# Reordering the opening of a two-block transformer kernel: tables ahead of the tokens, products that nobody reads, a modulation block ahead of the sum of squares

**Profiler page.** One profiled execution on the slowest core, in us unless ns is written; L12 is line 12 of the kernel. 1 busy time (PEld: TensorE's weight loads), 2 busy tenths in 40 slices (PEclk: granted clock), 3 DMA queues, 4 the chain that ended last, 5 costly groups with the idle time before them and its releaser, 6 DMA issues.

```text
span 1220.5 us, 23419 instructions
## 1 busy us (share of the span) xinstructions
PE 1154.5 (95%) x10175; PEld 798.8 (65%) x10175; DVE 552.0 (45%) x1125; ACT 337.6 (28%) x775; POOL 128.1 (10%) x177
## 2 busy tenths in 40 slices
PE   5999988788899999999999999999999989999997
PEld 2434867677788888888888887667687643333322
DVE  4499444445647999981223722563162130000001
ACT  4336244454413221101102102444420032111102
POOL 0002554444001001210000000000000010000000
PEclk9999999999999999999999999999999989999999
DMA  9981000000366444333543133111345459999993
GB/s 392 397 337 51 2 21 22 13 12 21 107 242 276 146 171 164 124 140 137 190 167 136 74 138 139 70 70 70 146 189 195 165 212 413 423 421 420 420 423 139
DMA packets 28262, 225.57 MB, mean 185 GB/s; under 512 B 3520, under 2 KB 5696, under 8 KB 7808
## 3 DMA queue, kind: packets, MB, share of 16 engines
q1 hardware_dynamic: 27616, 222.17, 46.6%
q0 software_dynamic: 400, 1.58, 0.4%
q10 hardware_dynamic: 144, 0.31, 0.1%
HBM read 220.91 MB, written 1.05 MB: 182 GB/s over the span
## 4 chain that ended last, share of the span: by engine, by line
PE 86%; DVE 6%; issue 3%; ACT 3%; POOL 1%; DMA 1%; SPq 0%; DVEq 0%; ACTq 0%
PE ps L844 35%; PE ps L1582 9%; PE ps L1339 6%; PE ps L1418 5%; PE ps L1630 5%; PE ps L976 5%; PE ps L1592 2%; PE ps L1470 2%; PE ps L978 2%; PE ps L876 1%; PE ps L1559 1%; DVE mem L2177 1%; PE ps L1095 1%; PE ps L1355 1%; PE ps L1455 1%
## 5 line engine op out<-in xcount | busy, mean ns | idle before, releaser
L844 PE MATMUL ps<-mem 128*128 128x256 f32 (+2 forms) x1952 | 475.7, 400 | 1.6 <-DVE mem L2594 1.0
L844 PEld LDWEIGHTS ps<-mem 128*128 128x128 f32 x1952 | 365.3, 189 | 103.3 <-issue 35.7
L2450 DVE SCALAR_TENSOR_TENSOR mem<-ps,mem 128x189 f32<-128x189 f32 (+2 forms) x352 | 148.2, 431 | 12.2 <-ACT mem L1914 1.4
L976 PE MATMUL ps<-mem 64*64 64x64 f32 (+1 forms) x2176 | 96.4, 233 | 18.3 <-issue 5.8
L1582 PE MATMUL ps<-mem 128*34 128x512 f32 x512 | 112.6, 593 | 0.0
L978 PE MATMUL ps<-mem 64*64 64x64 f32 (+1 forms) x2176 | 96.5, 234 | 7.2 <-issue 7.2
L976 PEld LDWEIGHTS ps<-mem 64*64 64x64 f32 x2176 | 82.7, 134 | 30.0 <-issue 10.6
L1694 ACT ACTIVATE mem<-ps 128x512 f32<-128x512 f32 (+4 forms) x110 | 68.5, 640 | 97.7 <-PE ps L978 69.7
L978 PEld LDWEIGHTS ps<-mem 64*64 64x64 f32 x2176 | 82.6, 134 | 11.1 <-issue 10.9
L1582 PEld LDWEIGHTS ps<-mem 128*34 128x34 f32 x512 | 29.6, 112 | 80.0 <-issue 79.8
L1339 PE MATMUL ps<-mem 128*128 128x256 f32 x352 | 76.6, 378 | 0.0
(11 more groups left out here) (320 smaller groups left out, 1234.7 us busy)
## 6 DMA issues: line engine op xcount, KB each, us to landing
mem<-experts SPq DMA_DIRECT2D x96, 1024.0 KB, 14.2
mem<-weights SPq DMA_DIRECT2D x42, 2048.0 KB, 8.4
mem<-late_ada SPq DMA_DIRECT2D x16, 1024.0 KB, 5.6
mem<-weights SPq DMA_DIRECT2D x3, 1536.0 KB, 6.5
mem<-weights SPq DMA_DIRECT2D x8, 512.0 KB, 4.1
mem<-tokens SPq DMA_DIRECT2D x1, 2048.0 KB, 8.0
mem<-mem SPq DMA_DIRECT2D x32, 64.0 KB, 2.1
mem<-consts SPq DMA_DIRECT2D x1, 1519.0 KB, 17.6
```

The source lines that it names most:

```text
L844: last = mm(bank(j % banks)[:, 0:nn], w[:, kc, c * P:(c + 1) * P], rr(kc), start=kc == 0, stop=kc == KD - 1)
L976: mm(out[hp, 0, j], lhs[hp, 0, j], rhs[hp, 0, j], start=True, stop=True)
L2450: n(stt(out=o, in0=src[:, r0 + dy:r1 + dy, c0 + dx:c1 + dx], scalar=prm("ffn_conv", tap * 2 * NG + j), in1=o, op0=ALU.mult, op1=ALU.add))
```

**Timings so far.**

| what | value |
|---|---|
| time, median of 3 runs | 1217.41 us (1214.72 to 1219.2) |
| profiled execution's own time | 1222.33 us |
| its span in the profile | 1220.5 us |
| TensorE busy over the span | 1154.5 us (95%) |
| tokens, issue to landing | 1.18 us + 8.0 us |
| constant tables, first columns, 129 KB: landing | at about 9.6 us |
| ScalarE's square root of the norm | 0.60 us, from 18.05 us |
| ScalarE's copy of modulation rows out of PSUM | 0.60 us, the first from 20.59 us |
| DMA over the first 60 us | 395 GB/s mean, hardly a pause until 47 us |

**Task.**

```python
mod_x = jax.nn.silu(c) @ ada_w[l] + ada_b[l]
mod_c = jax.nn.silu(c_ctx) @ ada_w[l] + ada_b[l]
sh1, sc1, g1, sh2, sc2, g2 = [m[:, None, :] for m in jnp.split(mod_x, 6, axis=-1)]
...
h = modulate(rms_norm(x, norm1_g[l]), sh1, sc1)
hc = modulate(rms_norm(ctx, norm1_g[l]), sh1c, sc1c)
...
u = h @ w_in
uc = hc @ w_in[:, FOURIER_W:]
```

**Change tried.** The constant tables are issued ahead of the tokens instead of behind them. After the condition's 8 products TensorE runs six 128x256 products into a bank that nobody reads (`BUSY_BEFORE_MOD`), then modulation block 0, and only then the norm's sum. ScalarE copies the modulation rows of block 0 between its squares and the square root, where before it copied the condition rows; it copies the condition rows after the root. TensorE waits for those copies ahead of the first projection, which writes the same banks.

```diff
             sp.dma_start(cond, dram["cond"]).then_inc(S("cond_in"), 16)
-            sp.dma_start(tokens, dram["tokens"]).then_inc(S("tokens_in"), 16)
             first = CONST["headones"][0]
             sp.dma_start(consts[:, 0:first], dram["consts"][:, 0:first]).then_inc(S("tables_in"), 16)
+            sp.dma_start(tokens, dram["tokens"]).then_inc(S("tokens_in"), 16)
...
             last.then_inc(S("mod_turned"), 1)
+            for _ in range(BUSY_BEFORE_MOD):
+                mm(bank(3)[:, 0:2 * P], ident, consts[:, 0:2 * P], start=True, stop=True)
+            early_mod(0)
             pe.wait_ge(*prepared("squares_added", KD - 1))
             mm(bank(7), cst("ones"), squares[:, 0, :], start=True, stop=True).then_inc(S("norm_sums"), 1)
-            pe.wait_ge(S("cond_act"), 1)
-            early_mod(0)
             turn_mod(0)
             early_mod(1)
             have_block(pe, FIRST_IN)
+            pe.wait_ge(S("cond_act"), 3)
             first_projection(0)
...
                 if name == "norm1":
-                    act.wait_ge(S("mod_turned"), COND_TURNED)
-                    for b0 in range(2):
-                        A(cond_rows[:, b0 * 512:(b0 + 1) * 512], bank(b0), ACT.Copy).then_inc(S("cond_act"), 1)
+                    keep_mod_rows(0)
                 act.wait_ge(S("norm_sums"), NORMS[name][0] + 1)
                 A(rt[:, 0:n], bank(b)[:, 0:n], ACT.Sqrt, scale=1.0 / width, bias=eps).then_inc(S("norm_roots"), 1)
+
+            def keep_mod_rows(n):
+
+                act.wait_ge(S("mod_rows"), n + 1)
+                if n >= 2:
+                    act.wait_ge(S("mod_turned"), COND_TURNED + n - 1)
+                A(mod_rows[:, n % 2, :], bank(4 + n % 2), ACT.Copy).then_inc(S("mod_rows_kept"), 1)
...
             norm("norm1", tokens, squares, KD, TB, 7, root, EPS)
+            act.wait_ge(S("mod_turned"), COND_TURNED)
+            for b0 in range(2):
+                A(cond_rows[:, b0 * 512:(b0 + 1) * 512], bank(b0), ACT.Copy).then_inc(S("cond_act"), 1)
             for n in range(N_ADA):
-                act.wait_ge(S("mod_rows"), n + 1)
-                if n >= 2:
-                    act.wait_ge(S("mod_turned"), COND_TURNED + n - 1)
-                A(mod_rows[:, n % 2, :], bank(4 + n % 2), ACT.Copy).then_inc(S("mod_rows_kept"), 1)
+                if n >= 1:
+                    keep_mod_rows(n)
```

More of the change, by code:

```diff
@@ L71 @@
 RAW_IN = 3
-BUSY_BEFORE_TOP, BUSY_BESIDE_TOP = 1, 5
+BUSY_BEFORE_MOD, BUSY_BEFORE_TOP, BUSY_BESIDE_TOP = 6, 1, 5
 BLOCK_PIECES = 4
```

**After the run.** The kernel needs nearly the same time, 0.49% more.

The changed kernel takes 1223.16 us (median of 5 runs, 1222.29 to 1225.19) against 1217.41 us before (1214.72 to 1219.2): ratio 1.0049, 95% interval 1.003 to 1.0067 (below, too, the interval stands behind the ratio). It is slower by 5.75 us, and its opening shows why.

A forecast was written before the change was run, and what follows sets the result against it. The prediction took the first projection's start, 24.31 us, to bound the opening. Root and reciprocal end as before, near 22.1; 0.3 us won at the modulation's columns, start 0.2 us earlier: 1217.2 us, range 1214.0 to 1220.5.

The forecast's parts named there:

- the tokens "0.3 us later": Opening loads: tables come some 6 us earlier, tokens 0.3 us later, so sums of squares end at about 16.2, not 15.89.
- block 0 landing "near 14.3 us": Opening loads: weights of modulation block 0 land near 14.3 us, counted back at 421 GB/s.
- running at the full clock: Modulation block 0 on TensorE: takes about 1.9 us at the full clock, to 16.2 us.
- count back from block 2: Weight loads: from block 2 landing at about 23.0 us, block 1 lands near 19.3 and block 0 near 14.3 us.
- the prediction's sum: Ahead of the norm's root: block 0 done at 16.2, then copy 0.60 and table load 1.28, to 18.1 us.
- only a shift of that start reaches the end: First projection, starting at 24.31 us: TensorE hardly pauses afterwards, 11.69 us busy in 11.80, so only its start matters.
- The hazard named on the slower side: Opening: block 0 lands or runs 2 us later than counted, holding up copy, table load, root and reciprocal: 1219.4 us.
- The upper bound: Projection start: block 2's weights keep their queue place, landing at about 23.0 us, so at most 1.3 us gained, 0.1%.

**Why the prediction was wrong.**

The prediction was 1217.2 us, no measurable change, within 1214.0 to 1220.5; the kernel took 1223.16.

**The main cause.** The change lengthens the opening, up to where TensorE works without a break, by 6.05 us in the trace; the medians differ by 5.75 us. Of the 6.05 us, 3.43 are a later start of the projection, and 2.62 are its first step and the small products behind it at half the clock: 5.79 us up to the second step in place of 3.17. The start is late because the norm's root is, by 3.87 us (0.44 us come back, since the modulation's columns no longer come last). The root now waits for modulation block 0: its weights land at 16.64 us in place of 14.4, TensorE takes 3.25 us over it, mostly at half the clock (0.55), and the copy of its rows (0.60) and the root's table load (1.28) follow in line. The tokens land 2.57 us late as well, but the root did not wait for them: the sums of squares were complete at 18.45 us, before TensorE was through with block 0 at 19.9.

Two things make the difference, the loads that come late behind the tables and the pause ahead of the projection: with the tokens put back ahead of the tables and the pause filled with unread products, the kernel took 1218.62 us, ratio 1.0005 (0.9988 to 1.0023) to the kernel before. One of the two alone did not do it: 1222.19 us with the tokens put back, 1220.37 with the pause filled. Putting the tokens back also ends TensorE's pause ahead of block 0, which then takes 1.92 us; no run parts that from the late loads.

**The step that failed first: the tokens "0.3 us later", and block 0 landing "near 14.3 us" and running at the full clock.** The prediction priced the tables' new place by their bytes (129 KB at 421 GB/s are 0.3 us) and kept the old landing times for all that follows. Its count back from block 2 was good for the kernel before, where block 0 landed at 14.4 us. Done again with block 2's landing in the changed kernel, 22.4 us after an issue near 3.0, it gives 16.7 us, and block 0 landed at 16.64. What it missed is that everything behind the tables came late: the tokens by 2.57 us, block 0 by 2.2, block 2 by 2.4.

From 4 to 8 us DMA moved 303 GB/s, its engines nearly as busy, where it had moved 403. Of the five kernels traced with the tables first, four were so late: squares from 11.56 to 11.91 us, block 0 landing 14.3 to 14.7 us after its issue. One was not (9.65 and 12.4 us), and neither were the three with the tokens first (9.02 to 9.21 us, and 12.1 to 12.3). TensorE's products are not the reason: held back until the tokens had landed, they left them as late (11.64 us). The one kernel that escaped is also the only one of the five in which nothing but the queue's order had been changed; whether that or chance spared it, and why the loads are slow behind the tables, stays open.

Block 0 then took 3.25 us and not 1.9, after 5.44 us of idle time on TensorE; with TensorE's products running right up to it, it took 1.92. So the root, which by the prediction's sum could begin at 18.1 us, began at 21.92.

**The second step that failed: "only a shift of that start reaches the end".** It took TensorE's work from the projection on as fixed in length, and did not ask what TensorE would do in the wait ahead of it. Before, block 1 ran right up to the projection. In the changed kernel block 1 ends at 23.6 us, TensorE idles 4.11 us until the modulated tokens come, and the granted clock is 0.50 from 27.7 to 32.3 us, so that a step of 2.39 us takes 4.60. Eight unread products in that pause kept the clock at 1.00 and the step at 2.39 us, and took 3.6 us off the kernel with the tokens first (2.37 us in its trace); nine took 2.8 us off the whole change (1.41 us in its trace). A pause of the engine that sets the time was paid twice here, once as waiting and once as slower work behind it. This agrees with the Trainium skill, "TensorE: Matmul & The Clock Gate", section "What's actually happening": the array's default is the throttled 1.2 GHz, and activity releases it to 2.4.

**What held.** The hazard named on the slower side, block 0 later than counted and copy, table load and root held up behind it, is what happened; its size was put at 2 us, where block 0 was done 3.7 us later than counted (19.9 us in place of 16.2), and it left out the projection's clock. The root's table load did stop being hidden: it ran from 14.46 to 15.74 us in the shadow of the additions, and from 20.62 to 21.90 us with the sum done at 20.99 us and waiting for it, 0.9 us. With the sum put back ahead of block 0 and the copy behind the root, the load ran at 15.85 us, hidden again, and the projection's first step took 2.39 us; that kernel took 1221.95 us, its tokens being 2.35 us late. The condition's products and the unread ones did fit ahead of block 0, ending at 11.24 us. The upper bound, at most 1.3 us to be gained, was not put to the test, and a bound on the gain says nothing of the loss: chances of 0.02 faster and 0.03 slower had treated the two sides alike.

**What to carry to other kernels.**

Work that is moved ahead on the engine that sets the time does not vanish: look at what is left for that engine in the wait where the work had been, and price the steps behind an emptied wait at half the clock as well; here that was 4.60 us in place of 2.39. An instruction that waits on another engine, put between the last use of one ScalarE table and the load of the next, brings the load into the open; here the sum waited 0.9 us for it. And when loads are reordered, take the landing times of all that follows from a trace of the new order; the bytes moved ahead, divided by the rate, gave 0.3 us here, and the loads behind came 2.2 to 2.6 us late.

**What the runs showed that was not expected.**

With a 129 KB table ahead of it, a 2 MB load took 9.9 to 10.2 us from issue to landing in four executions of five, with DMA at 300 to 348 GB/s from 4 to 8 us; in the fifth it took 8.0 us, at 422 GB/s. In the three with the load first it took 7.8 to 8.0 us, at 402 to 403 GB/s. The weight block behind it was late in the same four, by 2.0 to 2.4 us against the kernel before. The cause is not shown.

Unread products placed far ahead of the work did not keep it fast: the six of the change ended at 11.24 us, 5.44 us ahead of block 0, which ran mostly at half the clock (0.55). Where the same six ran right up to block 0, with the tokens first, it ran at 1.00 and took 1.92 us, and eight right ahead of the projection kept that at 1.00.

The clock also fell to half far from any change, for part of the stretch from 950 to 1000 us (0.93) in the profiled execution of the kernel before and not in that of the changed kernel (1.00). That stretch and another between 240 and 330 us took up most of the distance: a difference of 5.75 us between two kernels showed as 0.8 us between their profiled spans.
